# Copying the index columns of gathers and scatter-adds on GpSimd in a mixture-of-experts layer

## What was changed

POOL copies `idxg` and `idxs` out of `itab` itself, each copy followed by a wait of POOL for its own copy. DVE copies only `wcol` and waits for no landed additions; the wait that guards `yw` (and with it `wcol`) is put on ACT, just ahead of the operation that writes `yw`. The table `itab` is announced once.

```diff
             def gather(i, b):
-                pool.wait_ge(idx_s, i + 1)
+                pool.tensor_copy(idxg[b][:, 0:1], itab[:, bass.ds(i, 1)]).then_inc(gidx_s, 1)
+                pool.wait_ge(gidx_s, i + 1)
                 pool.sem_inc(pool_turn, 1)
...
             def scatter_add(i, b):
+                pool.tensor_copy(idxs[b][:, 0:1], itab[:, bass.ds(i, 1)]).then_inc(sidx_s, 1)
+                pool.wait_ge(sidx_s, i + 1)
                 pool.wait_ge(yw_s, i + 2)
...
                 pool.wait_ge(uz_s, 2 + b)
+                pool.wait_ge(idx_s, 1)
                 gather(b, b)
...
             def y_of(i, b):
                 act.wait_ge(slot_col, i + 1)
                 act.wait_ge(dn_mm, i + 1)
+                for h in range(2):
+                    act.wait_ge(added[h], 16 * (i + 1))
                 act.activation(yw[b], pair(2), ACT.Copy, scale=wcol[b][:, 0:1]).then_inc(yw_s, 1)
...
-                link(dve.tensor_copy(itab, bank(4)[:, 0:P]))
+                dve.tensor_copy(itab, bank(4)[:, 0:P]).then_inc(idx_s, 1)
                 link(dve.tensor_copy(wtab, bank(4)[:, P:2 * P]))
-                for b in range(2):
-                    dve.tensor_copy(idxg[b][:, 0:1], itab[:, b:b + 1]).then_inc(idx_s, 1)
...
-            def slot_columns(i, b):
-                dve.tensor_copy(wcol[b][:, 0:1], wtab[:, bass.ds(i, 1)])
-                dve.tensor_copy(idxs[b][:, 0:1], itab[:, bass.ds(i, 1)]).then_inc(slot_col, 1)
-
-            def gather_column(i, b):
-                dve.wait_ge(gathered[b], 8 * (i - b))
-                dve.tensor_copy(idxg[b][:, 0:1], itab[:, bass.ds(i, 1)]).then_inc(idx_s, 1)
+            def weight_column(i, b):
+                dve.tensor_copy(wcol[b][:, 0:1], wtab[:, bass.ds(i, 1)]).then_inc(slot_col, 1)
...
-            gather_column(2, 0)
-            gather_column(3, 1)
...
             def tile(i, odd):
                 act_of(i)
                 xt_rest(i + 1)
-                gather_column(i + AHEAD, 1 - odd)
-                for h in range(2):
-                    dve.wait_ge(added[h], 16 * i)
-                slot_columns(i - 1, 1 - odd)
+                weight_column(i - 1, 1 - odd)
                 rests(i)
                 act_rest(i)
                 next_down_rest(i)
             tiles(dve, tile, last)
-            for h in range(2):
-                dve.wait_ge(added[h], 16 * (last + 1))
-            last_tile(dve, last, slot_columns)
+            last_tile(dve, last, weight_column)
```

More of the change, by code:

```diff
@@ L387, in build @@
         idx_s = sem("idx_s")
+        gidx_s = sem("gidx_s")
+        sidx_s = sem("sidx_s")
         gathered = [sem("gathered_even"), sem("gathered_odd")]
```

## What the kernel has to compute

```python
def routed_moe(h, w_router, router_bias, w_gate, w_up, w_down):
    ...
    y = jnp.zeros((N + 1, D), jnp.float32).at[tok_buf].add(
        yb.reshape(P, D).astype(jnp.float32) * w_buf[:, None])
```

## Where the time went without the edit

| what | value |
|---|---|
| time, median of 3 runs | 1441.27 us (1436.18 to 1441.74) |
| profiled execution, time | 1441.16 us |
| profiled execution, span | 1439.4 us |
| PE busy | 1324.5 us (92%) |
| DVE busy | 899.3 us (62%) |
| ACT busy | 744.9 us (52%) |
| POOL busy | 572.1 us (40%) |
| chain that ended last, share of DMA y_acc<-arena,idxs | 14% |
| scatter-add issue on POOL (L796) | 166 times, 1765 ns mean |
| gather issue on POOL (L787) | 86 times, 1866 ns mean |

### One profiled run, no edit

How to read it: one execution, slowest core, us unless ns; L and a number is a source line. 1 busy time by engine, 2 the same in 40 slices (tenths; PEclk the granted TensorE clock), 3 DMA queues, 4 the chain that set the end, 5 groups by cost and what they waited for, 6 DMA issues and landing times.

```text
span 1439.4 us, 25691 instructions
## 1 busy us (share of the span) xinstructions
PE 1324.5 (92%) x5756; PEld 917.1 (64%) x5757; DVE 899.3 (62%) x1401; ACT 744.9 (52%) x1063; POOL 572.1 (40%) x359
## 2 busy tenths in 40 slices
PE   7999997899998999999999999999999999999950
PEld 2467654445445777777677677777777777777730
DVE  3566666916887646767667675677665456677616
ACT  4200006725334436666667674677655456676623
POOL 1100000013666522646455565455554555556530
PEclk9999999999999999999999999999999999999975
DMA  9944404042221636998999999889998788899855
GB/s 342 305 160 160 149 14 122 1 161 88 89 81 45 234 109 254 347 320 320 326 292 337 318 343 304 274 290 334 332 292 290 205 233 287 279 342 308 269 143 215
DMA packets 94697, 335.16 MB, mean 233 GB/s; under 512 B 24241, under 2 KB 26389, under 8 KB 69828
## 3 DMA queue, kind: packets, MB, share of 16 engines
q1 hardware_dynamic: 55720, 279.39, 51.8%
q0 software_dynamic: 38656, 55.16, 18.0%
q10 hardware_dynamic: 284, 0.16, 0.1%
HBM read 306.64 MB, written 62.32 MB: 256 GB/s over the span
## 4 chain that ended last, share of the span: by engine, by line
PE 54%; DMA 19%; DVE 10%; issue 6%; ACT 4%; POOL 2%; SPq 2%; DVEq 1%; ACTq 0%; POOLq 0%
DMA y_acc<-arena,idxs 14%; PE ps L1730 10%; PE ps L1732 9%; PE ps L1731 9%; PE ps L1589 7%; PE ps L1830 6%; PE ps L1810 3%; PE ps L1683 3%; DMA raw<-in_w_up_dram 3%; DMA arena<-in_w_ada_dram 2%; SPq L558 1%; PE ps L1594 1%; PE ps L1821 1%; POOL arena L766 1%; PE ps L1564 1%
## 5 line engine op out<-in xcount | busy, mean ns | idle before, releaser
L796 POOL DMA_INDIRECT y_acc<-arena,idxs x166 | 293.0, 1765 | 335.3 <-DMA y_acc<-arena,idxs 238.1
L498 DVE TENSOR_TENSOR lo_ring<-raw,hi_gate_up (+1 forms) x128 | 287.6, 2289 | 120.6 <-ACT hi_gate_up L999 82.8
L1730 PE MATMUL ps<-hi_gate_up,xTh 128*128 x664 | 266.3, 401 | 4.8 <-issue 2.6
L999 ACT ACTIVATE hi_gate_up<-raw (+1 forms) x128 | 238.1, 1908 | 62.8 <-issue 35.4
L1732 PE MATMUL ps<-hi_gate_up,xTl 128*128 x664 | 259.9, 391 | 0.0
L1731 PE MATMUL ps<-lo_ring,xTh 128*128 x664 | 259.7, 391 | 0.0
L787 POOL DMA_INDIRECT arena<-h_rows,idxg x86 | 160.4, 1866 | 83.8 <-DVE idxg L1439 53.3
L1830 PE MATMUL ps<-raw,aT 128*128 x332 | 157.9, 598 | 2.6 <-ACT aTh L1059 2.6
L1730 PEld LDWEIGHTS ps<-hi_gate_up,xTh 128*128 128x128 f32 x664 | 125.1, 188 | 34.5 <-issue 10.3
L1731 PEld LDWEIGHTS ps<-lo_ring,xTh 128*128 128x128 f32 x664 | 124.8, 188 | 25.5
L1732 PEld LDWEIGHTS ps<-hi_gate_up,xTl 128*128 128x128 f32 x664 | 124.7, 188 | 24.9
(11 more groups left out here) (254 smaller groups left out, 1917.7 us busy)
## 6 DMA issues: line engine op xcount, KB each, us to landing
raw<-in_w_gate_dram SPq DMA_DIRECT2D x64, 1024.0 KB, 7.0
raw<-in_w_up_dram SPq DMA_DIRECT2D x64, 1024.0 KB, 10.2
raw<-in_w_down_dram SPq DMA_DIRECT2D x64, 1024.0 KB, 9.2
arena<-in_w_ada_dram SPq DMA_DIRECT2D x32, 512.0 KB, 6.4
arena<-in_x_prompt_dram SPq DMA_DIRECT2D x16, 512.0 KB, 7.2
arena<-in_w_ada_dram SPq DMA_DIRECT2D x3, 2048.0 KB, 16.7
x_rows<-arena SPq DMA_DIRECT2D x8, 512.0 KB, 2.9
h_rows<-arena SPq DMA_DIRECT2D x8, 512.0 KB, 2.6
```

Of the source, the lines that this page charges most:

```text
L498: return eng.tensor_tensor(lo_of(e, m), raw_of(e, m), hi_of(e, m).bitcast(F32), ALU.subtract)
L796: pool.indirect_dma_start(out=y_acc[h], out_offset=bass.IndirectOffsetOnAxis(ap=idxs[b][:, 0:1], axis=0), in_=yw[b][:, HALF[h]], in_offset ...
L999: act.activation(hi_of(e, m), raw_of(e, m), ACT.Copy).then_inc(round_gu, 1)
L1730: pe.matmul(out, at_h[:, k, :], w_h, start=first, stop=False)
```

## Timing with the edit

The kernel now needs 0.76% more time.

The changed kernel takes 1453.66 us in the median of 20 runs (1441.48 to 1468.78), the kernel before 1440.98 us (1436.18 to 1443.15). The ratio is 1.0076, with a 95% interval of 1.0056 to 1.0095: slower by 0.8%, where 1436 us was forecast, and outside the range of 1427 to 1448 us. The runs of the changed kernel also spread over 27 us, those of before over 7 us. Two of the 20 runs of the changed kernel lie over 1.5% above the fastest and are left out of the ratio; the profiled execution (1463.1 us) is one of them, so its stalls are larger than those of the median.

A forecast was written before the change was run, and what follows sets the result against it. PE was taken as the bound in the expert loop, but not everywhere, with chained scatter-adds in crowded DMA stretches. Sum: 1441.3 - 5.5 (PE stalls) + 0.5 (POOL's copies) = 1436.3 us; predicted 1436 us, range 1427 to 1448.

The forecast's parts named there:

- 0.5 us for POOL's copies: Expert loop, POOL: two one-column copies per tile, estimated 0.5 us each, counted as 0.5 us in all.
- The rival that was named: POOL's copies, held by DVE's long operations, delay additions: 0.5 us on some 25 tiles, about 1454 us; slower by over 0.5%: 0.16.
- the 5.5 us: Expert loop: PE's stalls in 7 places, behind DVE's late low part of the activations, taken off by moving the wait.

## Afterwards

### Why the prediction was wrong

**The main cause.** The change put two small copies per tile on GpSimd (POOL), and they cost some 13 us: with the wait for landed additions moved in the same way, the kernel took 1440.0 us without them (ratio to the kernel before 0.9984, 0.9967 to 1.0002) and 1453.7 us with them (1.0076, 1.0056 to 1.0095). Many of the copies were held until the subtraction running on VectorE (DVE) had ended. Ahead of the gather they took 1.25 us in the mean and up to 2.7 us, where one that nothing holds takes 0.77 us. Ahead of the scatter-add they took 0.48 us in the mean and up to 2.1 us, where one that nothing holds takes 0.20 us. Some 0.8 us more went by from a copy's end to the indirect DMA that uses it, as POOL waits for its own result. POOL works in order, so gathers and additions went out later: the landings of additions made up 33% of the chain that ended last, against 14% before, and TensorE (PE) waited 39.6 us for gathered rows, in the profiled run, where it had waited 1.0 us.

That DVE's subtractions hold the copies is shown by shortening them: with each 2.29 us subtraction cut in four and POOL's program untouched, the changed kernel fell from 1453.7 to 1439.7 us (0.9980, 0.9954 to 1.0006), the copies to 0.85 and 0.36 us, and PE's wait for gathers to 6.8 us. Not all of that fall comes by the copies: the gather's own issue became shorter too, 1184 ns after 1477 ns. In the kernel before the same cut gave nothing (1.0003), but with the wait moved and no copy on POOL it gave 0.39% (0.9984 to 0.9945). So the copies cost 0.92% beside long subtractions and some 0.35% beside short ones. The wait has its part as well: unused copies added to the kernel before cost 0.62% (1.0037 to 1.0088) when POOL waited for them, and nothing clear of noise when it did not (1.0014, 0.9993 to 1.0035), though they were as long in the mean (0.83 and 1.07 us, against 0.99 and 0.96 us). Memsets in their place, which read nothing, cost nothing with the same wait (1.0001).

**The step that failed: 0.5 us for POOL's copies.** The prediction estimated 0.5 us for each copy and counted only 0.5 us in all, because POOL was idle for 42 of 100 us. Measured, on top of the moved wait, they cost 0.92%, some 13 us; with the waits for landings left on DVE they cost 1.58% (1.0126 to 1.0190), some 23 us. Two errors lie in it. The price of the two copies with their waits was up to 1.25 + 0.73 and 0.48 + 0.43 us per tile (the waits are 60.4 and 35.3 us over 83 tiles), 2.9 us rather than 1; somewhat less in truth, since the first copy's record overlaps the end of the addition ahead of it. And POOL's idle time was no reserve where the copies stand: POOL works in order, so a copy between the right-half addition and the gather delays the gather and everything behind it, while the idle time lay further on, in the waits for landings.

**The rival that was named is what happened.** The prediction gave as its strongest way to a slower time that POOL's copies are held up by DVE's long operations, with 1454 us, and a 16% chance for slower by over 0.5%. The time is 1453.7 us. The mechanism is the right one: additions did set more of the pace (33% of the chain, 14% before), though PE met it as a wait for gathers, which POOL issues in order with them. The near agreement of the number is partly luck: 25 tiles and 0.5 us were guesses, and they were added to the 1441.3 us of the kernel before, without the 5.5 us that the moved wait was to give; with it they make 1448.3 us. The chance was too low: DVE was busy for some 62 of 100 us, much of it in operations of 2.3 us, and both stood in the profile before.

**What the Trainium skill says here, and the trace.** The Trainium skill, SBUF — State Buffer, section "Who interferes with whom", states that a DVE instruction with two SBUF inputs contends with a GpSimd instruction that reads SBUF, not with one that only writes it. The Trainium skill's section "Summary: rules for kernel authors" on the same page states that then the second to issue blocks until the first has finished. The runs agree: DVE's subtractions have both inputs in SBUF; a POOL copy whose forerunner on POOL ended at 913.91 us, during the subtraction from 913.43 to 915.72, ended at 915.75; and of the memsets put in the copies' place, none took more than 124 ns ahead of the scatter-add and 689 ns ahead of the gather, where copies took up to 2252 and 2930 ns, and they cost nothing (ratio 1.0001).

**What was right.** The moved wait does take a stall off PE: the 5.5 us in which PE waited for the low part of the activations no longer show. Its size was not met where DVE's subtractions are long. With the wait moved and no copies on POOL the ratio was 0.9984 (0.9967 to 1.0002), 2 to 3 us rather than 5.5 us and not clear of nothing, and PE waited 8.3 us for gathers instead. With the subtractions cut in four it was 0.9945 (0.9927 to 0.9964), some 8 us, and PE's waits for gathers and for `aTl` were 1.7 and 1.2 us. The forecast of 1436 us is thus about what another kernel does, in which the index columns stay off POOL and DVE works in shorter pieces: 1435.1 us.

**What stays open.** With short subtractions POOL's copies still cost about 0.3% (1.0035 against 1.0003 with the waits for landings on DVE, 0.9980 against 0.9945 with them on ACT); why was not shown. And with long ones, POOL's copies cost 1.58% when DVE makes no index columns and 0.78% (1.0053 to 1.0103) when it goes on making unused ones; as this shrinks with the subtractions it is probably where the two engines meet, but that was not shown by itself.

### What to carry to other kernels

A tiny operation is priced by what it has to wait for on its engine and behind it, not by its length: look at what the engine it shares a path with is running at that point, and at what stands in order behind it. A share of idle time on an in-order engine is a reserve only if it lies between the new work and the next thing that others wait for. Where a large operation must run beside small ones on GpSimd, cutting it is cheap (here four starts instead of one cost nothing that could be measured), and the memsets, which only write, were not held.

### What the runs showed of the hardware that was not expected

- DVE's long subtractions also lengthen POOL's issue of a gather, even without any copy on POOL: in the kernel before, the gather's issue took 1866 ns in the mean, and 1158 ns with the subtractions cut in four. The scatter-add's issue stayed at 1765 and 1794 ns.
- From the end of a copy on POOL to the start of the indirect DMA that waits for it on the same engine 0.83 us went by; where POOL had nothing to wait for, an indirect DMA followed the one before it by 0.3 us.
- Halving the subtractions (1.22 us) gave as much as quartering them (0.68 us), 1439.3 and 1439.7 us, though the gather's copy still took 1.07 us in the mean with the one and 0.85 us with the other. The loss did not follow the copies' length in proportion; that POOL absorbs such work up to a limit would fit, but was not shown.
- In the stretch from 600 to 700 us, where PE was busy for 89.5 us, its mean granted clock was 0.97, that is the upper level of 2.4 GHz but for a short part at 1.2 GHz; before, busy for 97.2 us, it stayed at 1.00. In six places between 600 and 1380 us of the changed kernel, 20.5 us in all, the clock was at the lower level just after PE had waited 2.0 to 3.9 us for gathered rows. After the wait that ended at 660.97 us, eight transposes took 1.97 us, where eight at 647.90 us took 1.09 us. After two other waits, of 3.2 and 3.7 us, it did not fall. So a late gather can cost more than its wait: half of these 20.5 us, some 10 us, is an estimate of the most that it adds here. How much of the loss this is was not shown.
